# Another order of the RWKV pieces on all engines, and earlier requests for the merge's weights

## What was changed

The call order inside the loop body is rewritten for GpSimd, TensorE, ScalarE and VectorE. Part of it is a rotation: pieces that stood at the top of iteration `t` stand at the bottom of iteration `t - 1`. Some pieces also change places with their neighbours. On SyncE two stores of low-rank rows come earlier by 2 and 4 iterations. The merge's weights (`Wpa`, `Wpb`, `Wg`) are asked for in four parts in the iterations 34 to 37 of the Pool loop rather than behind it. The wait for the second group of RWKV constants (`d_dc2`) moves from ahead of the loops of TensorE and VectorE to the first output.

```diff
--- before.py
+++ after.py
 def D_pool(p):
+            def merge_weights(q):
+                if not 0 <= q < 4:
+                    return
+                if q == 0:
+                    for k_ in ("Pr", "Pk", "Pv", "praw", "ss", "D2"):
+                        p.wait_ge(*DP.to(k_, NU - 1))
...
+                cols = slice(q % 2 * 512, (q % 2 + 1) * 512)
+                if q < 2:
+                    p.dma_start(out=Wpa[:, :, cols], in_=...).then_inc(d_e1, 16)
+                    p.dma_start(out=Wpb[:, :, cols], in_=...).then_inc(d_e1, 16)
+                p.dma_start(out=Wg[:, :, q * 512:(q + 1) * 512], in_=...).then_inc(d_e1, 16)
             for t in range(-8, NU + 16):
-                root_y(t - 8)
-                scale_y(t - 8)
-                key_rows(t - 2)
-                restore_v(t - 1)
-                save_low(t - 1, 1)
-                restore_low(t - 1, 0)
+                merge_weights(t - NU - 2)
+                restore_k(t - 1)
+                save_r(t - 1)
+                restore_r(t)
                 save_low(t - 1, 0)
-                r_rows(t - 2)
-                save_low(t - 2, 2)
+                save_low(t - 1, 2)
+                k_rows(t - 2)
+                first_W(t - 5)
                 restore_low(t, 2)
-                restore_k(t - 1)
-                save_v(t - 2)
-                save_r(t - 1)
-                kept_state(t - 7)
-                k_rows(t - 2)
+                root_y(t - 7)
                 restore_low(t, 1)
+                scale_y(t - 7)
+                save_v(t - 1)
+                r_rows(t - 1)
+                kept_state(t - 6)
+                key_rows(t - 1)
                 save_k(t - 1)
-                first_W(t - 5)
-                restore_r(t)
-            (the waits and the eight requests for Wpa, Wpb and Wg)
+                restore_v(t)
+                restore_low(t + 1, 0)
+                save_low(t, 1)
...
 TensorE, the loop
-            pe.wait_ge(d_dc2, 96)
             for t in range(-8, NU + 16):
-                last_tokens(t - 1)
-                turn_y(t - 10)
-                turn_v(t - 5)
-                turn_bk(t - 5)
-                step_L(t - 5, 3)
-                state(t - 6, 1)
-                step_NW(t - 5, 3)
+                gate(t - 10)
                 low_proj(t, 2)
-                gate(t - 10)
                 norm_sum(t - 1)
                 step_L(t - 5, 4)
                 step_NW(t - 5, 4)
...
+                low_proj(t, 1)
                 low_proj(t, 0)
-                low_proj(t, 1)
                 proj_r(t)
+                turn_state(t - 6)
                 step_NW(t - 5, 6)
...
                 proj_v(t)
-                turn_state(t - 6)
+                step_NW(t - 4, 1)
                 step_L(t - 4, 1)
-                step_NW(t - 4, 1)
                 state(t - 5, 0)
...
                 step_L(t - 4, 2)
                 step_NW(t - 4, 2)
+                last_tokens(t)
+                turn_y(t - 9)
                 solve(t - 5, 1)
+                turn_bk(t - 4)
+                turn_v(t - 4)
+                step_L(t - 4, 3)
+                state(t - 5, 1)
+                step_NW(t - 4, 3)
 ScalarE, the loop
             for t in range(-8, NU + 16):
-                square_y(t - 7)
-                low_tanh(t - 1, 0)
-                scaled_v(t - 1)
-                evac_N(t - 5, 1)
                 evac_L(t - 5, 1)
-                decay_tanh(t - 1)
-                low_tanh(t - 5, 2)
                 key_square(t - 1)
+                low_tanh(t - 1, 2)
                 evac_Rh(t - 6, 1)
+                decay_tanh(t - 1)
                 rate_tanh(t - 1)
                 evac_N(t - 5, 2)
                 evac_L(t - 5, 2)
+                evac_last(t - 1)
                 evac_Uu(t - 6, 1)
+                evac_Vt(t - 5)
                 gamma_end(t - 1)
-                evac_last(t - 1)
-                evac_Vt(t - 5)
                 gamma(t - 1)
...
+                gamma_inv(t - 1)
                 low_scaled(t, 2)
-                gamma_inv(t - 1)
...
                 evac_y(t - 6)
+                low_scaled(t, 0)
+                evac_L(t - 5, 5)
+                low_scaled(t, 1)
+                low_tanh(t - 4, 1)
                 evac_Rh(t - 5, 0)
-                evac_L(t - 5, 5)
-                low_scaled(t, 0)
-                low_scaled(t, 1)
                 scaled_r(t)
                 scaled_k(t)
                 evac_Uu(t - 5, 0)
-                low_tanh(t, 1)
+                square_y(t - 6)
+                low_tanh(t, 0)
+                scaled_v(t)
+                evac_N(t - 4, 1)
 VectorE, the loop
-            v.wait_ge(d_dc2, 96)
             for t in range(-8, NU + 16):
-                var_y(t - 7)
-                half_state(t - 6)
-                mix_v(t - 1)
-                mask_G2(t - 5)
-                bonus_v(t - 10)
-                decay_sums(t - 1)
-                evac_W(t - 5, 1)
                 norm_gain(t - 10)
                 key_scale(t - 1)
+                state_sum(t - 6)
                 rate_keys(t - 1)
-                state_sum(t - 6)
                 evac_W(t - 5, 2)
...
                 mix_k(t)
+                var_y(t - 6)
                 state_out(t - 6)
+                half_state(t - 5)
+                mix_v(t)
+                low_half(t - 2, 2)
+                low_half(t - 6, 1)
+                mask_G2(t - 4)
+                bonus_v(t - 9)
+                decay_sums(t)
+                evac_W(t - 4, 1)
```

More of the change, by code:

```diff
@@ L1145, in scale_y @@
                 p.tensor_tensor(out=y_, in0=y_, in1=yv[c % 2][:].unsqueeze(2).broadcast_to([128, 8, 64]), op=ALU.mult).then_inc(*DG.by("scl", c))
+            def merge_weights(q):
[4 more added lines that the diff above has]
+                        p.wait_ge(*DP.to(k_, NU - 1))
+                    for k_ in ("A", "Bf", "rk"):
+                        p.wait_ge(*DV.to(k_, NU - 1))
+                    for k_ in ("R", "KT", "svr", "svk", "svv"):
+                        p.wait_ge(*DG.to(k_, NU - 1))
+                    p.wait_ge(*DA.to("kk2", NU - 1))
+                cols = slice(q % 2 * 512, (q % 2 + 1) * 512)
+                if q < 2:
+                    p.dma_start(out=Wpa[:, :, cols], in_=w_pa_d.rearrange("(kc p) c -> p kc c", p=128)[:, :, cols]).then_inc(d_e1, 16)
+                    p.dma_start(out=Wpb[:, :, cols], in_=w_pb_d.rearrange("(kc p) c -> p kc c", p=128)[:, :, cols]).then_inc(d_e1, 16)
+                p.dma_start(out=Wg[:, :, q * 512:(q + 1) * 512], in_=w_in_v[:, :, A_COLS + SH + q * 512:A_COLS + SH + (q + 1) * 512]).then_inc(d_e1, 16)
             p.memset(pwc[:, 0:1], 64e-5).then_inc(*DG.by("eps"))
@@ L1150, in D_pool @@
             for t in range(-8, NU + 16):
-                root_y(t - 8)
-                scale_y(t - 8)
-                key_rows(t - 2)
-                restore_v(t - 1)
-                save_low(t - 1, 1)
-                restore_low(t - 1, 0)
+                merge_weights(t - NU - 2)
+                restore_k(t - 1)
+                save_r(t - 1)
+                restore_r(t)
                 save_low(t - 1, 0)
-                r_rows(t - 2)
-                save_low(t - 2, 2)
+                save_low(t - 1, 2)
+                k_rows(t - 2)
+                first_W(t - 5)
                 restore_low(t, 2)
-                restore_k(t - 1)
-                save_v(t - 2)
-                save_r(t - 1)
-                kept_state(t - 7)
-                k_rows(t - 2)
-                restore_low(t, 1)
-                save_k(t - 1)
-                first_W(t - 5)
-                restore_r(t)
[L1171 to L1183, removed]
+                root_y(t - 7)
+                restore_low(t, 1)
+                scale_y(t - 7)
[3 more added lines that the diff above has]
+                key_rows(t - 1)
+                save_k(t - 1)
+                restore_v(t)
+                restore_low(t + 1, 0)
+                save_low(t, 1)
             for i in range(4):
@@ L1209, in D_sync @@
                     s.dma_start(out=lw[:], in_=lr_d[cg - 4, 0:128, :]).then_inc(d_lwi, 16)
-                if low(t - 1 - 8, 1):
-                    e = t - 1 - 8
+                if low(t - 1 - 6, 1):
+                    e = t - 1 - 6
                     s.wait_ge(*DV.to("Sl", e))
                     s.dma_start(out=lr_d[e // 4, 128:256, :], in_=xg[e // 4 % 3][:]).then_inc(d_xgo, 16)
-                if low(t - 1 - 6, 2):
-                    e = t - 1 - 6
+                if low(t - 1 - 2, 2):
+                    e = t - 1 - 2
                     s.wait_ge(*DV.to("Sl", e))
@@ L1277, in low_proj @@
                 if k == 0:
+                    if low(e, 1):
+                        pe.wait_ge(*DV.to("ml", e))
                     if e >= 1:
@@ L1281, in low_proj @@
                 if k == 1:
-                    if low(e, 0):
-                        pe.wait_ge(*DV.to("ml", e))
                     if e >= 1:
@@ L1310, in proj_k @@
```

(22 more changed lines are left out.)

## The program it belongs to

```python
def rwkv7_time_mix(p, prev, wkv0, lw):
    shifted = jnp.concatenate([prev[:, None], pf[:, :-1]], axis=1)
    xm = pf + (shifted - pf) * lw['mu_shift']
    r, k, v, xw, xa, xg = split_cols(xm, ...)
    log_w = -jax.nn.softplus(-(lw['w0'] + jnp.tanh(xw) @ lw['w2'])) - 0.5
    decay = jnp.exp(-jnp.exp(log_w))
    a = jax.nn.sigmoid(lw['a0'] + xa @ lw['a2'])
    gate = jax.nn.sigmoid(xg) @ lw['g2']
    ...
    def step(S, inp):
        sa = jnp.einsum('bhij,bhj->bhi', S, -kk_t)
        S = (S * w_t[:, :, None, :] + sa[..., None] * (kk_t * a_t)[:, :, None, :]
             + v_t[..., None] * k_t[:, :, None, :])
        return S, jnp.einsum('bhij,bhj->bhi', S, r_t)
    ...
    yn = ((y - mean) * lax.rsqrt(var + GN_EPS)) * lw['gn_w'] + lw['gn_b']
    out = (yn + bonus) * gate
    ...
# the merge
merged = sigmoid(gate_a) * (o_a @ w_proj_a) + sigmoid(gate_b) * (o_b @ w_proj_b)
out = merged @ lw['w_out']
```

## Where the time went without the edit

| what | value |
|---|---|
| time before | 2520.36 us, median of 3 runs (2398.35 to 2527.12) |
| profiled execution, its own time | 2400.57 us |
| span of its slowest core (core 6) | 2398.6 us |
| medians of the two dies | 2388.2 and 2389.2 us, clock 0.935 and 0.936 |
| TensorE busy | 2078.3 us (87%) |
| VectorE / ScalarE / GpSimd busy | 1282.9 / 983.2 / 636.4 us |
| chain that ended last | PE 65%, DVE 13%, issue 9%, ACT 5%, DMA 3%, POOL 2%, POOLq 2% |
| first and last projection of the RWKV stage | 659.6 and 1417.9 us |
| first matmul of the merge | 1600.2 us |

### Profiler output for the unedited kernel

How to read it: one execution, slowest core, us unless ns; L and a number is a source line. 1 busy time by engine, 2 the same in 40 slices (tenths; PEclk the granted TensorE clock), 3 DMA queues, 4 the chain that set the end, 5 groups by cost and what they waited for, 6 DMA issues and landing times.

```text
span 2398.6 us, 64316 instructions; the slowest of 8 cores (2371.1 to 2398.6 us)
## 1 busy us (share of the span) xinstructions
PE 2078.3 (87%) x22995; PEld 1195.4 (50%) x23179; DVE 1282.9 (53%) x2132; ACT 983.2 (41%) x2257; POOL 636.4 (27%) x804
## 2 busy tenths in 40 slices
PE   2798999887388999989999997659999799999998
PEld 1455554443135666556666665425444455555443
DVE  3575665887346777768877875414434322222222
ACT  5465665665135655545555654211222221111111
POOL 0344223434122443544434442200101011111000
PEclk9999999998678999989999997669999899999999
DMA  9823414431300001341000001291333255544132
GB/s 232 194 95 111 109 42 78 119 111 46 90 5 24 26 10 37 36 64 31 22 27 15 20 10 35 64 177 44 123 112 74 80 84 60 60 54 53 62 106 88
DMA packets 152178, 169.69 MB, mean 71 GB/s; under 512 B 74524, under 2 KB 120220, under 8 KB 151232
## 3 DMA queue, kind: packets, MB, share of 16 engines
q1 hardware_dynamic: 66848, 122.27, 16.2%
q0 software_dynamic: 85024, 43.29, 14.7%
HBM read 157.95 MB, written 50.88 MB: 87 GB/s over the span
## 4 chain that ended last, share of the span: by engine, by line
PE 65%; DVE 13%; issue 9%; ACT 5%; DMA 3%; POOL 2%; POOLq 2%; DVEq 1%; SPq 1%; ACTq 0%
PE ps L1256 26%; PE ps L2675 13%; PE ps L2540 8%; PE ps L2690 7%; PE ps L477 4%; DVE t_nr L750 3%; PE ps L2531 3%; POOLq L162 2%; POOL t_kb L707 1%; DMA t_Axst<-x 1%; ACT t_Pq L639 1%; DVE t_t2k L736 1%; DVE t_oq L787 1%; PE ps L2315 1%; DVE t_t1k L735 1%
## 5 line engine op out<-in xcount | busy, mean ns | idle before, releaser
L1256 PE MATMUL ps<-t_hc,t_Wr 128*128 128x512 bf16 (+1 forms) x804 | 200.9, 395 | 35.8 <-DMA t_g2b<-g 22.4
L2784 DVE TENSOR_TENSOR t_actT<-t_sgl,ps 128x410 bf16<-128x410 f32 (+1 forms) x110 | 64.1, 582 | 240.8 <-PE ps L2675 240.8
L477 PE MATMUL ps<-t_W,t_hT 128*128 128x512 bf16 x736 | 180.4, 394 | 12.0 <-issue 5.2
L2675 PE MATMUL ps<-t_hF,t_WG 128*128 128x410 bf16 (+1 forms) x880 | 171.0, 336 | 0.0
L2675 PE MATMUL ps<-t_hF,t_WU 128*128 128x410 bf16 (+1 forms) x880 | 170.9, 336 | 0.0
L639 ACT ACTIVATE t_Pq<-ps,t_nm 128x256 bf16<-128x256 f32 (+1 forms) x384 | 158.9, 442 | 22.8 <-DVE t_mx L758 15.2
L2690 PE MATMUL ps<-t_Wd,t_actT 128*128 128x512 bf16 (+1 forms) x733 | 160.7, 379 | 0.9 <-issue 0.2
L2729 ACT ACTIVATE t_sgl<-ps 128x410 f32<-128x410 f32 (+1 forms) x110 | 56.5, 513 | 246.5 <-PE ps L2675 246.5
L648 ACT COPY t_Pk<-ps 128x1024 bf16<-128x1024 bf16 (+1 forms) x96 | 82.5, 860 | 177.2 <-PE ps L526 177.2
L1256 PEld LDWEIGHTS ps<-t_hc,t_Wr 128*128 128x128 bf16 (+1 forms) x864 | 79.3, 101 | 123.0 <-issue 45.2
L2540 PE MATMUL ps<-t_hc,t_Wg 128*128 128x512 bf16 x502 | 119.4, 390 | 18.3 <-POOLq L162 17.3
(11 more groups left out here) (364 smaller groups left out, 4480.9 us busy)
## 6 DMA issues: line engine op xcount, KB each, us to landing
t_hc<-hT_scr SPq DMA_DIRECT2D x12, 1024.0 KB, 6.6
kv_p<-t_kv SPq DMA_DIRECT2D x21, 512.0 KB, 2.9
num_scr<-t_nr SPq DMA_DIRECT2D x32, 264.0 KB, 3.1
t_nr<-num_scr SPq DMA_DIRECT2D x16, 528.0 KB, 3.7
t_Axst<-x SPq DMA_DIRECT2D x16, 512.0 KB, 10.6
t_Rx<-x SPq DMA_DIRECT2D x16, 512.0 KB, 4.6
x_scr<-t_Rx SPq DMA_DIRECT2D x16, 512.0 KB, 2.9
t_Yx<-x_scr SPq DMA_DIRECT2D x16, 512.0 KB, 5.3
```

The lines of the kernel that those rows point to most:

```text
L477: ins = pe.matmul(pb[M1_ if j == 1 else M0_], lhsT=hT[:, kc, tok0:tok0 + d * 127 + 1:d], rhs=W3[k % 2][j][:, kc, :], start=(kc == 0), stop ...
L1256: return pe.matmul(out, lhsT=lhsT, rhs=rhs, start=start, stop=stop, skip_group_check=True)
L2675: ins = pe.matmul(pb[2 * (i % 2) + j][:, 0:n_], lhsT=W[f % 2][:, kc, :], rhs=hF[:, kc, hc0:hc0 + n_], start=(kc == 0), stop=(kc == 7), ski ...
```

## Expected

The prediction took the RWKV stage to be bound by TensorE in its steady part and by waits at its two ends. Start, end and order gave 2400.6 - 8 - 11 - 10 = 2372 us, between 2335 and 2410.

## Measured

Faster: a run takes 0.52% less time than it did.

The changed kernel takes 0.9948 of the time before, with a 95% interval of 0.9933 to 0.9963: 9 to 16 us less, about 12.5 us. The medians of all runs are 2387.74 us (20 runs) against 2398.62 us. The runs above 2500 us, 4 of the 20 before (its first two among them) and 7 of the 20 after, come from a lower clock of a die and are left out of the ratio. The profiled execution took 2384.08 us; its slowest core is core 4.

The account below looks back on a forecast made before the run.

Parts of the forecast that it names:

- the new order of the pieces: Reordered pieces in the RWKV loop let VectorE and ScalarE serve TensorE sooner or later; 10 us less, uncertainty 20 either way.
- both ends: RWKV stage's start (constants' wait, 8 us less) and end (merge weights asked for early, 11 us less), both bound by waits.
- near 651: Start of the RWKV stage: TensorE's first projection moves from 659.6 to about 651 us, 8 us less.
- that stretch: End of the RWKV stage, around its last four outputs and the barrier: TensorE under half busy, so 11 us come back.
- the 65: Steady part, 745 to 1480 us: TensorE busy 670 of 735 us, at most 65 us open to a better order.
- The rival: In the loop, a piece ahead of its input costs 2 us in each of 32 steps: about 2445 us; slower by over 2%: 0.07.
- The sum: Whole kernel: 2400.6 - 8 - 11 - 10 = 2372 us, for start, end and order, 1.2% less.

## Looking back

### Why the prediction was wrong

The forecast was 2372 us, 28 us less than the profiled 2400.6: 8 us at the RWKV stage's start, 11 us at its end, 10 us from the new order of the pieces. Measured were 9 to 16 us less. The mechanisms of both ends were right and the order was given too much; one cost was left out, and it took back most of the end's gain.

**The main cause of the outcome.** Three parts were gained and one was lost. The start of the stage became 9.2 us shorter, the stretch from the last output store to the barrier 13.4 us, and the new order is worth 3 to 5 us in the traces. Against this the 7 MB of merge weights, now in flight while the last blocks of the recurrence are solved, cost about 10 us. With the requests put back behind the loop, the time from the last projection to the last output store falls from 171.0 to 161.5 us, and the whole body of the stage (first projection to last output store) from 914.9 to 903.7 us. The end's gain by that same comparison was 13.8 us, so the early requests brought 3 to 4 us net. In the old order they brought nothing in the traces: 14.1 us gained at the end, 15.0 us lost in the body. (The ratios, 0.9961 without and 0.9934 with them, leave room for some 6 us of gain there, with overlapping intervals.) The split by the medians of one execution adds up to some 18 us, more than the 12.5 us of the repeated runs; medians of the cores and the slowest core differ by such amounts from run to run.

**"The projections should start near 651: 8 us less, all of it on the path."** Right. This was the wait for the second group of constants, moved away from the start. With this wait alone moved, the kernel took 0.9961 of the time (0.9938 to 0.9985), 9 us less, and the time from the first request to the first projection fell from 19.1 to 10.4 us.

**"Only the part behind the last output comes back: 11 us less, not 46."** Right in size: the chain of waits charged GpSimd's queue with 46 us, but the last four outputs ran beside that wait until 16 us before the barrier, and 13.4 us came back. I allowed 4 us for the last store; the barrier opened 2.1 us after its issue.

**"TensorE is busy for under half of that stretch, so nothing else limits it."** This is the step that failed. It looked only at the stretch that the transfers left, not at the one that they moved into, and so the sum had nothing for what they cost there. In the last five blocks of the recurrence, before the stage's last outputs (about 110 us of work), TensorE works on a dependent chain of small matmuls, with hardly any projections left to fill a gap. In the changed kernel these blocks took 119.3 us, with 12.9 us of idle time of TensorE for which the profile shows no semaphore ("issue gaps"); with the requests behind the loop 109.8 us with 3.7 us; with the same requests cut to an eighth of the bytes 110.4 us with 5.2 us. In the old order the early requests made a larger loss, 123.9 against 110.1 us. So the transfers in flight cause the loss, not the order and not the asking for them.

**"I take 10 us off the 65, with an uncertainty of 20 either way."** Too large. The 65 us were TensorE's idle time in the steady part of the stage. With both ends alike the new order shortened the body from 908.8 to 903.7 us, to within some 3 us, and the stretch from first to last projection was 3 to 4 us shorter in the four kernels that have it. The repeated runs do not show even that: 0.9961 of the time in the old order, 0.9964 in the new one, both with the requests behind the loop. TensorE stayed busy for 672 of 735 us, against 670. The rival, a piece placed ahead of its input that holds up every step for 2 us, did not happen: it would have made the body 64 us longer.

**The sum.** With 5 us for the order instead of 10, the ends as measured, and 11 us for what the body lost to the transfers instead of nothing, the same sum gives 2400.6 - 9 - 13 - 5 + 11 = 2385 us, beside 2384 us for the profiled execution and 2382 to 2391 us for the interval of the ratio. The range's lower half, down to 2335 us, had no term behind it but the order.

**What the transfers do to TensorE.** The records of the traces show where the gaps stand. The page of the profile of each of the seven kernels lists the same packets on one queue (packets, MB, share of the 16 engines):

```profile
q8 instruction: 197, 3.23, 0.6%
```

That is 197 packets of 16.4 KB. TensorE has 50,458 records on most cores (matmuls, weight loads and its sequencer's), which is 26 more than 197 times 256. In the five blocks of all seven kernels TensorE has 63 issue gaps of 1.5 us or more, 25 of them in the changed kernel and one in each of the three kernels without early requests. Counted along the records, on cores whose traces hold equally many, all 63 lie within 4 records of a whole multiple of 256 from one another. And each ends 1.0 to 1.9 us after a packet of q8 has come in, a packet that came in during the gap. In the changed kernel the issue gaps at these places sum to 10.9 us, with the requests behind the loop to 2.2 us; issue gaps elsewhere are 1.5 and 1.2 us. The reading that fits all of this: TensorE stands at the start of a block of 256 of its instructions until that block is there, and with the weights in flight the block comes late. The Trainium skill, in "Runtime: NRT & Kernel Launch", section "Instruction fetch mechanics", says that an engine's sequencer refills its instruction memory in 16 KiB blocks through its own DMA queue, and calls the cost "mostly hidden". The packet size and the separate queue agree; here some 9 us in five blocks were not hidden.

What stays open is what holds the block up. During one gap of 3.6 us GpSimd's queue filled the DMA engines, but no run here tells apart a busy engine, the packet's way through memory and a late request for it.

### What to carry to other kernels

A load that is moved from a wait into running work is not free when it lands beside a chain of many small dependent instructions: price it by the idle time it takes away less the stalls it brings, and look for "issue" gaps that start a few microseconds after the requests. To name such a gap, count the engine's instructions between the gaps and compare with the instruction packets of the DMA view. Ask for the load as late as still hides it, or where the engine that bounds has independent work to fill gaps: here two iterations later measured 0.9918 instead of 0.9948, with overlapping intervals. And a wait that the chain charges with 46 us may be worth only the part in which no other work runs; read when the next releaser would have let go.

### What the runs showed of the hardware

The gaps on TensorE come with the transfers: about 4 us of issue gaps in 110 us with 14% mean DMA load, 13 us in 119 us with 49%. All 63 of 1.5 us and more stand a multiple of 256 of TensorE's records apart, to within 4, and end 1.0 to 1.9 us after a 16.4 KB instruction packet has come in. In the old order TensorE itself also got slower over these blocks, busy for 91.7 rather than 85.7 us while the granted clock fell from 0.81 to 0.74. In the new order clock and busy time changed little (0.81 to 0.78, 86.2 to 87.5 us). Why the two orders differ in this was not tried.
